# Unread products of TensorE in two more waits of a two-layer decoder trunk

**Profiler page.** One profiled execution on the slowest core, in us unless ns is written; L12 is line 12 of the kernel. 1 busy time (PEld: TensorE's weight loads), 2 busy tenths in 40 slices (PEclk: granted clock), 3 DMA queues, 4 the chain that ended last, 5 costly groups with the idle time before them and its releaser, 6 DMA issues.

```text
span 1440.7 us, 19436 instructions
## 1 busy us (share of the span) xinstructions
PE 1317.6 (91%) x7508; PEld 804.4 (56%) x7508; DVE 582.9 (40%) x1383; ACT 413.6 (29%) x864; POOL 146.5 (10%) x158
## 2 busy tenths in 40 slices
PE   6999999899898999988699999998989989999883
PEld 5455758677455555555264567486764545555441
DVE  2364428777215222211153652387771242221113
ACT  4332133477022111111145121435760401111110
POOL 0000000000001233322200000000000013332221
PEclk9999899899898999999899998998999999999997
DMA  7111312000846999999752003210019479999995
GB/s 234 60 66 43 128 60 88 1 1 15 335 195 253 385 415 417 416 417 417 291 164 101 30 30 117 90 59 1 1 59 376 176 300 416 416 417 416 419 402 228
DMA packets 83259, 304.58 MB, mean 211 GB/s; under 512 B 24352, under 2 KB 34848, under 8 KB 55392
## 3 DMA queue, kind: packets, MB, share of 16 engines
q1 hardware_dynamic: 71968, 286.51, 50.5%
q0 software_dynamic: 11200, 16.83, 3.2%
HBM read 294.87 MB, written 28.33 MB: 224 GB/s over the span
## 4 chain that ended last, share of the span: by engine, by line
PE 77%; DMA 10%; DVE 7%; SPq 3%; issue 1%; ACT 1%; POOLq 0%; POOL 0%; DVEq 0%; ACTq 0%
PE bank L691 18%; PE bank L974 12%; PE bank L694 9%; PE bank L1077 8%; PE bank L956 6%; DMA area<-moe_w_up 4%; DMA X<-moe_w_up 4%; PE bank L749 4%; PE bank L767 3%; SPq L536 2%; PE bank L944 2%; DVE area L1472 2%; PE bank L758 2%; PE bank L827 2%; PE bank L878 1%
## 5 line engine op out<-in xcount | busy, mean ns | idle before, releaser
L691 PE MATMUL bank<-area 128*128 128x256 f32 (+3 forms) x896 | 262.2, 452 | 0.0
L974 PE MATMUL bank<-area 128*64 128x256 f32 x1856 | 219.8, 391 | 18.2 <-DMA area<-moe_w_up 16.6
L691 PEld LDWEIGHTS bank<-area 128*128 128x128 f32 x896 | 171.7, 194 | 78.5 <-issue 57.2
L1472 DVE TENSOR_TENSOR area<-bank,C 128x512 f32<-128x512 f32 x78 | 54.0, 692 | 347.6 <-PE bank L944 326.5
L974 PEld LDWEIGHTS bank<-area 128*64 128x64 f32 x1856 | 137.9, 140 | 81.7 <-issue 20.8
L956 PE MATMUL bank<-area 128*64 128x512 f32 x544 | 131.7, 605 | 1.5 <-DVE area L2040 1.5
L694 PE MATMUL bank<-area 128*128 128x512 f32 x288 | 126.4, 595 | 0.0
L1077 PE MATMUL bank<-area 128*128 128x512 f32 x256 | 113.4, 603 | 2.3 <-DVE area L1440 2.3
L1235 ACT ACTIVATE area<-bank 64x256 f32<-64x256 f32 x68 | 25.7, 377 | 295.7 <-PE bank L974 295.7
L1125 POOL DMA_INDIRECT area<-h_rows,area x68 | 69.4, 1020 | 261.0 <-PE bank L944 218.6
L1105 POOL MEMSET area<- 128x1024 f32 x2 | 1.9, 951 | 873.2 <-PE bank L897 873.2
(11 more groups left out here) (295 smaller groups left out, 1468.9 us busy)
## 6 DMA issues: line engine op xcount, KB each, us to landing
area<-moe_w_down SPq DMA_DIRECT2D x68, 1024.0 KB, 28.5
area<-moe_w_gate SPq DMA_DIRECT2D x58, 1024.0 KB, 21.4
area<-moe_w_up SPq DMA_DIRECT2D x58, 1024.0 KB, 27.0
area<-w_in SPq DMA_DIRECT2D x8, 2048.0 KB, 8.2
X<-moe_w_gate SPq DMA_DIRECT2D x10, 1024.0 KB, 24.2
X<-moe_w_up SPq DMA_DIRECT2D x10, 1024.0 KB, 28.9
area<-w_out SPq DMA_DIRECT2D x4, 2048.0 KB, 7.7
area<-y_rows SPq DMA_DIRECT2D x8, 1024.0 KB, 8.0
```

The costliest lines, as they stand in the source:

```text
L691: last = pe.matmul(t[:, 0:n], hT[:, k, c * P:(c + 1) * P], w[:, k, a:a + n], start=(k == 0), stop=(k == KD - 1))
L974: last = pe.matmul(psum[2 + u][SLOTS * j:SLOTS * (j + 1), 0:FF], hgT[:, u, k % 4, SLOTS * (k // 4):SLOTS * (k // 4 + 1)], wgu[i][:, j, k, ...
L1472: return dve.tensor_tensor(o, a, c, ALU.mult)
```

**Old kernel.**

| what | value |
|---|---|
| median of 3 runs | 1442.32 us (1437.08 to 1442.56) |
| profiled execution, its time and span | 1442.5 us, 1440.7 us |
| mean granted clock of TensorE | 0.952 |
| PE, DVE, ACT busy | 91%, 40%, 29% of the span |
| granted clock, layer 0, 264 to 268 us | 1.00 |
| 272 to 276, 276 to 280, 280 to 285 us | 0.50, 0.50, 0.82 |
| 360 to 365, 365 to 370, 370 to 375, 375 to 380 us | 0.87, 0.50, 0.60, 1.00 |
| 446 to 450, 450 to 455, 455 to 460 us (router) | 1.00, 1.00, 0.59 |
| granted clock, layer 1, 984 to 988, 988 to 992, 992 to 996, 996 to 1000 us | 0.62, 0.53, 0.90, 0.67 |
| 1070 to 1075, 1075 to 1080, 1080 to 1085 us | 0.87, 0.50, 0.95 |

**Computes.**

```python
for l in range(DEPTH):
    h = rms_norm(x, norm_mix[l])
    (a_q, a_k, a_v, b_q, ..., d_q, d_kv, d_g) = jnp.split(h @ w_in[l], split_at, axis=-1)
    y_a = diff_attention(a_q, a_k, a_v, ...)      # 8 score maps, softmax, rms_norm of the output
    y_b = mlstm(...)
    y_c = hgrn2(...)
    y_d = nsa(d_q, d_kv, d_g, ...)                # compressed, selected and window attention
    mixed = jnp.concatenate([y_a, y_b, y_c, y_d], axis=-1)
    x = x + mixed @ w_out[l]
    x = x + hier_moe(rms_norm(x, norm_ffn[l]), ...)
```

**Modification.** Four unread products of 512 columns are put behind the last "qk" transpose, into the bank that the compressed scores take, and five ahead of the wait for the outputs 0 and 1, into the bank of "yt" tile 0. Both are in each layer.

```diff
                 pe.wait_ge(s["qkn_ready"], l + 1)
                 to_channels(l, "qk", tok)
+                kept_busy(take(pe, (l, "cs")), 4)
                 for k in range(KD):
                     copied(pe, (l, "qk", k))
                 compressed_scores(l)
...
                 attend(l)
                 for k in YT_ORDER:
+                    if k == 0:
+                        kept_busy(take(pe, (l, "yt", k)), 5)
                     pe.wait_ge(s["y_ready"], 3 * l + (2, 1, 1, 3)[k // 2])
                     turned(l, "yt", k, Y[k // 2][:, :, (k % 2) * P:(k % 2 + 1) * P])
```

**Outcome.** New time over old: 0.9956, so close to no change.

| | before | changed |
|---|---|---|
| median of 16 runs each | 1442.28 us | 1436.36 us |
| lowest to highest | 1436.66 to 1448.35 us | 1432.88 to 1442.35 us |
| ratio (95% interval) | | 0.9956 (0.9944 to 0.9968) |
| span of the profiled execution | 1440.7 us | 1435.0 us |
| mean granted clock | 0.952 | 0.958 |

The change takes 0.44% off, 6.3 us of 1442.28 by the ratio (4.6 to 8.1 us by its interval). Single executions of one kernel spread over about 10 us, so what one trace saves is read from stretches and not from its span.

A forecast was written before the change was run, and what follows sets the result against it. The path was taken to alternate between TensorE, at its lower clock, and VectorE. Savings of 3.3 and about 2 us (queries and keys) and 4.3 us (last outputs) made 9.6, less 1: 1433.5 us, 8 in 10 between 1427 and 1440.

The forecast's parts named there:

- The most likely class: Whole kernel: faster by over 0.5%, chance 0.62; within 0.5% had 0.34, slower 0.04.
- the overruns of 0.7 us: Layer 1: unread products outlast the waits of 3.09 and 4.24 us by about 0.5 and 0.2 us.
- the strongest case against: Fillers overrun, the clock falls anyway microseconds later, costing the same stretch further on; only overruns are left, 1443.5 us.
- The unread products' own cost: Four last 3.6 us, five 4.5 us; they fit layer 0's waits of 4.19 and 5.55 us.
- Last outputs: Last turns save 1.2 us per layer, layer 0's output projection 2.1 us; 4.3 us after the overrun.
- Queries and keys, layer 1: Compressed scores at full clock save 1.8 us, less overrun, plus a little of the second slow stretch: about 2 us.
- second slow stretch: Layer 1, behind 995 us: avoiding a little of it was to add to the saving at queries and keys.
- Queries and keys, layer 0: Compressed scores at full clock save 1.8 us, and VectorE's 1.54 us wait for attention's products counts too: 3.3 us.
- The 1 us taken off the sum: Allowance because the clock may still fall, as after the router's filler, to 0.59 in 455 to 460 us.

**Why the prediction was right, and where it was off.**

The forecast was 1433.5 us, 8.8 us below the kernel before, in a range of 1427 to 1440. Measured were 1436.36 us and a saving of 6.3 us (4.6 to 8.1). Direction and range held, and so did the mechanism but for the clock at the start of attention, where one step failed (queries and keys, below). The most likely class, faster by over 0.5%, did not: it came to 0.44%. (The terms, 9.6 us less 1, add up to 8.6 us, 1433.7; and the overruns of 0.7 us alone would have made 1443.0 us of the kernel before, not the 1443.5 us named as the strongest case against.)

**Main cause, shown.** The unread products (the "filler") keep TensorE's granted clock at 1.00 (2.4 GHz) through waits behind which it had run at 0.50 (1.2 GHz). Ahead of the last turned outputs of layer 0, the 16 transposes behind the wait took 3.67 us in one group at 0.50, and take two groups of 1.09 us at 1.00; the output projection behind them had its first 27 records in 14.11 us and now has its first 39 in 16.98 us. From the first turned output to the first addition of the projection's result it is 18.28 us instead of 21.71. With the filler at this wait alone the same stretch took 18.31 us, and with the filler at the other wait alone 21.11 us, so it belongs to this filler. The Trainium skill, page "TensorE: Matmul & The Clock Gate", section "Loop structure matters more than you think", shows a loop in which TensorE idles through a long DMA wait and the matmul behind it "runs cold". Here the wait was one of 5.55 us for VectorE, and the pair 3.67 and 1.09 + 1.09 us agrees.

**The unread products' own cost: right.** Four products were put at 3.6 us and five at 4.5 us; they took 3.60 and 4.46. In layer 1 they were to outlast the two waits by 0.5 and 0.2 us. The first did by about 0.2; the second did not: the last transposes start 7.46 us behind the first turned output, as before.

**Last outputs: right to 0.3 us in the traces, and low against more of them.** 4.3 us was forecast for the turns and the output projection of both layers; the pair of traces shows 3.43 + 1.17 = 4.6. The small share of layer 1 rested on an execution in which the clock had come back early. Four such stretches without these unread products took 21.71, 19.43, 21.11 and 21.70 us, 21.0 on average; the six with the five long products took 18.26 to 18.31. That is 2.7 us per layer.

**Queries and keys, layer 1: right in size, in part by luck.** About 2 us were forecast: 1.8 for the compressed scores, less 0.5 for the overrun, plus a little (0.7 by the sum) for a second slow stretch some 10 us further on; 1.9 us were measured. The scores did save 1.8 us (3.65 to 1.89). But the second slow stretch stayed: the clock was 0.65 and 0.50 in 990 to 994 us, as it had been 0.80, 0.50 and 0.85 in 994 to 1000 us. What made up for it was an overrun of 0.2 us and a wait of VectorE of 0.36 us for attention's products that went away.

**Queries and keys, layer 0: the step that failed.** For the four unread products behind the turned queries and keys, the forecast added 1.8 us for the compressed scores and 1.5 us for VectorE's wait on attention's first products, 3.3 us. The scores did run in 1.97 instead of 3.64 us. But the step that the wait of 1.54 us would vanish was wrong: it was 1.55 us afterwards, because the clock fell as those products began all the same (0.80 in 276 to 278 us, 0.50 in 278 to 280 us). It fell again at 284 us (0.51), where the kernel before had 1.00. From the first turned query to the first attention product of 512 columns the saving was 1.25 us: 1.7 up to the turned compressed probabilities, less 0.4 lost in the second fall. That this is the clock and not VectorE's own chain was shown by one more unread product behind the scores in layer 0 and two ahead of the compressed probabilities in both layers: the clock stayed at 1.00, the wait was gone, the stretch took 25.61 us instead of 27.50 (28.75 in the kernel before). That kernel measured 1433.11 us, 0.9939 (0.9914 to 0.9963) of the kernel before; the interval holds the changed kernel's 0.9956, so it is the trace that shows this, not the whole time. The 3.3 us would have been about right (3.14) with the clock held. The 1 us taken off the sum for a clock that falls anyway named the right risk and was too small: it cost 2 us here.

**What stays open.** The stretches behind the two waits, in both layers, save 7.7 us in the pair of traces and the runs 6.3; the interval holds both. With the unread products at one wait only, the kernels measured 1.3 us (first wait; interval from 4.2 saved to 1.4 lost) and 2.6 us (second wait; from 5.5 saved to 0.3 lost) less, where the stretches in their own traces save 2.9 and 4.6. By the averages of all traces the stretches save more than in the pair, 8.4 us: 1.2 and 1.8 us behind the queries and keys, 2.7 us per layer behind the last outputs. A part may be given back in the router: from its last products to the experts it took 25.6 to 27.1 us (26.6 on average) in four stretches without unread products at the second wait, and 26.6 to 28.5 us (27.5 on average) in eight with them. That would be 1.8 us in two layers and leave 6.6 of 8.4 us, an estimate from these averages. The ranges overlap, two of the longest, 28.3 and 28.5 us, come from the slowest of twelve runs, and no run isolates it. The experts' part, in which TensorE waits for weights that come by DMA (18.8 us in the changed kernel's profile), gave nothing back: 269.4 us before and 269.6 after, from its start in layer 1 to the end.

**What to carry to other kernels.**

Where an engine waits for others and then comes back at half clock, unread work in the wait is worth the slow stretch behind it, if it fits: compare its length at full clock with the wait in each layer. But price the slow stretch by following the granted clock over the next waits too; a clock held at one wait can fall a few microseconds later, and then only part of the saving is there. Take the length of such stretches from several executions, since the moment at which the clock comes back differs from run to run.

**What the runs showed of the hardware.**

- The moment of the clock's return varies: the same stretch of the same instructions, from the first turned output of layer 1 to the first addition of the projection's result, took 19.43 us in one trace and 21.70 us in another; the clock came back about 11.8 us behind its start in the one and 16.9 us in the other. The windows read 1.00 or 0.50, and values between only where it changed inside. The Trainium skill, "TensorE: Matmul & The Clock Gate", section "What's actually happening", says that in three measured kernels the clock events held two levels only, half and full; the windows agree.
- The clock can fall with hardly an idle moment ahead of it. In the router of the kernel with unread products at the second wait alone, TensorE was busy 7.99 of 8 us in 426 to 434 us, at a clock of 1.00, then idle for 0.69 us, and at about 434.8 us the clock fell (0.70 in 434 to 436 us, 0.50 in 436 to 438 us). In the changed kernel it fell at about 277.2 us, behind 3.6 us of unread products and 1.97 us of compressed scores with idle gaps of 0.76 and 0.86 us.
- Eighteen unread products of 64 columns (4.13 us) held the clock through the second wait in one layer (0.28 us idle behind them) and lost it in the other (1.59 us idle), where five of 512 columns (4.46 us) held it in all six waits seen.
